# Signals by piece, a new order of small work, and two load queues in an encoder trunk with a mixture of experts

### Which function is being tuned?

```python
h = rms_norm(x, norm_mix)
xa, ba, ca, val_b, gate_b, uv_c, gate_logits = split(h @ w_in)       # 10 x 1024 columns
y_a = (ba * depthwise_conv(ca * xa, conv_a)) @ w_a_out                # 3 taps
y_b = silu(layer_norm(depthwise_conv(val_b * sigmoid(gate_b), conv_b))) @ w_b_out   # 31 taps
y_c = (u * (w_s applied to chunks of layer_norm(v) + b_s)) @ w_c_out  # u, v = split(gelu(uv_c))
x = x + (sum of sigmoid(gate_i) * y_i) @ w_o
h = rms_norm(x, norm_ffn)
# top-1 of 4 groups, in it the top-2 of 8 experts; 32 experts of 1024 -> 512 -> 1024
x = x + sum over the two experts of wgt * ((silu(h @ w1[e]) * (h @ w3[e])) @ w2[e])
out = rms_norm(x, norm_final)
```

### What does the change do?

- Start: each low piece of the first two pairs of weights (two of eight k each) has its own signal to TensorE, where a half had one. ScalarE converts the first weights before it waits for the parameters, and takes the squares of x after the conversions of the second pair began. VectorE forms all eight hp_lo before the sums of squares.
- Routing: the store indices (`row_y`), which wait for matmuls of their own, are computed after the table instead of before it. Every expert's count is taken as at least 1. Two matmuls whose result nobody reads follow the row matmuls on TensorE.
- Expert loop: the store indices of an item pair are copied at the start of its turn, not between the result and its store; the loop's first turn is written out.
- End: the second expert's results are loaded by ScalarE's queue, the first's by the sync queue.

```diff
+WARM_ROWS = 2
 # sync
             for t in range(TT):
-                for k in range(2):
-                    sp.dma_start(got[k][t][:, :], ys[k * T + t * P:k * T + (t + 1) * P, :]).then_inc(gathered[t], 16)
+                sp.dma_start(got[0][t][:, :], ys[t * P:(t + 1) * P, :]).then_inc(gathered[t], 16)
 # tensor
             for k in range(K):
                 pe.wait_ge(S["hp_lo_ready"], k + 1)
-                if k == 0:
-                    pe.wait_ge(S["w_half_ready"], 1)
-                elif k == K // 2:
+                if k == K - 2:
                     pe.wait_ge(S["w_lo_ready"], 1)
+                elif k % 2 == 0:
+                    pe.wait_ge(S["w_piece_ready"], k // 2 + 1)
...
-            pe.wait_ge(S["w_half_ready"], 2)
             for k in range(K):
-                if k == K // 2:
+                if k == K - 2:
                     pe.wait_ge(S["w_lo_ready"], 2)
+                elif k % 2 == 0:
+                    pe.wait_ge(S["w_piece_ready"], k // 2 + 4)
...
             last.then_inc(S["rows_ps"], 1)
+            for _ in range(WARM_ROWS):
+                nc.tensor.matmul(mm[0][1][:, :], ident, cst[:, 0:T], start=True, stop=True)
             pe.wait_ge(S["tab_ready"], 1)
 # scalar
+            first_half(0, 0)
             act.wait_ge(S["par_ld"], 16)
-            first_half(0, 0)
             plain(0)
             first_half(0, 1)
             plain(1)
-            square_x(0)
             plain(2)
-            square_x(1)
             plain(3)
             first_half(1, 0)
-            square_x(2)
+            square_x(0)
             first_half(1, 1)
-            square_x(3)
+            for c in range(1, K // 2):
+                square_x(c)
...
+            act.wait_ge(S["all_stored"], 1)
+            for t in range(TT):
+                act.dma_start(got[1][t][:, :], ys[T + t * P:T + (t + 1) * P, :]).then_inc(gathered[t], 16)
 # gpsimd
             for s in range(2):
-                for half, taken, done in ((0, S["w_hi_half"], S["w_half_ready"]), (1, S["w_hi_ready"], S["w_lo_ready"])):
+                for half, taken in ((0, S["w_hi_half"]), (1, S["w_hi_ready"])):
                     pool.wait_ge(taken, s + 1)
                     for k in (4 * half, 4 * half + 2):
-                        last = TTo(w_lo[s][:, :, k:k + 2, :], w_raw[s][:, :, k:k + 2, :],
-                                   w_hi[s][:, :, k:k + 2, :].bitcast(F32), ALU.subtract)
-                    last.then_inc(done, 1)
+                        TTo(w_lo[s][:, :, k:k + 2, :], w_raw[s][:, :, k:k + 2, :],
+                            w_hi[s][:, :, k:k + 2, :].bitcast(F32), ALU.subtract)\
+                            .then_inc(S["w_piece_ready"] if k < K - 2 else S["w_lo_ready"], 1)
...
+            def store_rows(i, s, stored):
+                if stored is not None:
+                    pool.wait_ge(y_st[s], stored)
+                nc.gpsimd.tensor_copy(item_rows[s][:, :], row_y[:, s, ds(i, 1)]).then_inc(S["y_rows"], 1)
+
             def store(i, s):
                 n = 2 * i + s
+                pool.wait_ge(S["y_rows"], n + 1)
                 pool.wait_ge(S["y_copied"], n + 1)
-                nc.gpsimd.tensor_copy(item_rows[s][:, :], row_y[:, s, ds(i, 1)]).then_inc(S["y_rows"], 1)
-                pool.wait_ge(S["y_rows"], n + 1)
                 pool.sem_inc(S["y_store"], 1)
...
-            with pool.Fori(0, pairs) as i:
+            pool.wait_ge(S["rows_ready"], 2)
+            store_rows(0, 0, None)
+            store_rows(0, 1, None)
+            fetch_pair(0 + 2)
+            store(0, 0)
+            store(0, 1)
+            with pool.Fori(1, pairs) as i:
+                store_rows(i, 0, 16 * i)
+                store_rows(i, 1, 16 * i)
                 fetch_pair(i + 2)
                 store(i, 0)
                 store(i, 1)
 # vector
+            for k in range(K):
+                dve.wait_ge(S["hp_hi_ready"], k + 1)
+                STT(hp_lo[:, k, :], xt[:, k, :], par[:, k, V_GM:V_GM + 1], hp_hi[:, k, :].bitcast(F32),
+                    ALU.mult, ALU.subtract).then_inc(S["hp_lo_ready"], 1)
             for c in range(K // 2):
-                for k in (2 * c, 2 * c + 1):
-                    dve.wait_ge(S["hp_hi_ready"], k + 1)
-                    STT(hp_lo[:, k, :], xt[:, k, :], par[:, k, V_GM:V_GM + 1], hp_hi[:, k, :].bitcast(F32),
-                        ALU.mult, ALU.subtract).then_inc(S["hp_lo_ready"], 1)
                 dve.wait_ge(S["xsq_ready"], c + 1)
                 TTo(xsq[:, 2 * c, :], xsq[:, 2 * c, :], xsq[:, 2 * c + 1, :], ALU.add).then_inc(S["xsq_sum"], 1)
...
-            step(TTo(cmp, over(count, [P, E, 8], 2), over(cst[:, C_THR:C_THR + 8], [P, E, 8], 1), ALU.is_gt))
+            step(STT(cmp, over(count, [P, E, 8], 2), 1.0, over(cst[:, C_THR:C_THR + 8], [P, E, 8], 1), ALU.max, ALU.is_gt))
...
-            dve.wait_ge(S["rows_ps"], 2)
-            step(STT(row_y[:, :, :].rearrange("p s i -> p (s i)"), mm[1][1][:, 0:2 * RUNS], 2.0,
-                     half_of[:, :, :].rearrange("p s i -> p (s i)"), ALU.mult, ALU.add))
             step(V.tensor_reduce(itemf[:, :], owner, AX.X, ALU.add))
...
             dve.sem_inc(S["tab_ready"], 1)
+            dve.wait_ge(S["rows_ps"], 2)
+            step(STT(row_y[:, :, :].rearrange("p s i -> p (s i)"), mm[1][1][:, 0:2 * RUNS], 2.0,
+                     half_of[:, :, :].rearrange("p s i -> p (s i)"), ALU.mult, ALU.add))
+            dve.sem_inc(S["rows_ready"], 1)
```

More of the change, by code:

```diff
@@ L234, in build @@
             y_ps y_copied x1T_ready x1_sq_ready x1_sq_summed lgT_ready wr_ld wr_scaled preset_done
-            both_added final_root first_added fin_ready out_done w_half_ready found_ready rows_ps
+            both_added final_root first_added fin_ready out_done w_piece_ready found_ready rows_ps
             rows_ready x_rows y_rows x_fetch y_store w_hi_half hp_hi_ready hp_lo_ready gate_scaled
```

### Where does the old version spend its time?

The page is one execution under the profiler, slowest core; times in us unless marked ns, Lnnn a source line. Parts: engine busy times, 40 slices in busy tenths (PEclk is TensorE's granted clock), DMA queues, the critical chain, the costliest instruction groups (busy, mean ns, idle before and its releaser), DMA issues.

```text
span 1194.8 us, 14559 instructions
## 1 busy us (share of the span) xinstructions
PE 1090.6 (91%) x4908; PEld 679.9 (57%) x4909; DVE 453.7 (38%) x703; ACT 286.8 (24%) x362; POOL 409.0 (34%) x382
## 2 busy tenths in 40 slices
PE   6999999999999999999999479979999977997880
PEld 4788888888788888888876323323333322332220
DVE  5999999454365235522211620100111100100005
ACT  5422232223354234423221301101111100110012
POOL 4544666455684355454451001111111101111110
PEclk8999999999999999999999679999999998999995
DMA  6122222222223132223256749999999999999955
GB/s 227 71 106 107 75 100 106 106 81 95 106 105 106 71 141 105 105 80 105 105 211 290 294 200 425 425 427 425 429 427 426 425 429 426 428 427 427 428 213 215
DMA packets 32331, 283.75 MB, mean 237 GB/s; under 512 B 6606, under 2 KB 6750, under 8 KB 12976
## 3 DMA queue, kind: packets, MB, share of 16 engines
q1 hardware_dynamic: 25856, 271.03, 55.8%
q0 software_dynamic: 6448, 12.36, 2.8%
HBM read 281.26 MB, written 13.63 MB: 247 GB/s over the span
## 4 chain that ended last, share of the span: by engine, by line
PE 72%; DMA 16%; DVE 4%; POOL 3%; issue 3%; ACT 0%; SPq 0%; POOLq 0%; DVEq 0%; ACTq 0%
PE mm L555 16%; DMA ew<-in_w 15%; PE mm L354 15%; PE mm L355 15%; PE mm L353 15%; PE mm L566 6%; POOL w_lo L860 2%; PE tr L540 1%; POOL sqv_sum L902 1%; PE st L547 1%; DMA xt<-in_xT 1%; PE st L471 1%; DVE x_tok L1398 1%; DMA got<-ys 1%; DVE hp_lo L1010 1%
## 5 line engine op out<-in xcount | busy, mean ns | idle before, releaser
L860 POOL TENSOR_TENSOR w_lo<-w_raw,w_hi 128x512 fp32r<-128x512 f32 x216 | 281.7, 1337 | 244.3 <-ACT w_hi L632 244.3
L555 PE MATMUL mm<-ew,xgT 128*64 128x512 f32 x1152 | 275.6, 623 | 42.5 <-DMA ew<-in_w 38.4
L353 PE MATMUL mm<-h_hi,w_hi 128*128 128x512 f32 x576 | 225.5, 391 | 0.0
L354 PE MATMUL mm<-h_lo,w_hi 128*128 128x512 f32 x576 | 224.3, 389 | 0.0
L355 PE MATMUL mm<-h_hi,w_lo 128*128 128x512 f32 x576 | 224.3, 389 | 0.0
L555 PEld LDWEIGHTS mm<-ew,xgT 128*64 128x64 f32 x1152 | 81.3, 142 | 208.8 <-issue 159.0
L1387 DVE TENSOR_TENSOR eup<-mm,esig 128x256 f32<-128x256 f32 x36 | 15.3, 424 | 410.5 <-ACT esig L812 410.5
L1080 DVE SCALAR_TENSOR_TENSOR tr<-zb_pad,par,tr 128x512 f32<-128x512 f32 x232 | 154.7, 739 | 0.0
L566 PE MATMUL mm<-ew,eactT 128*64 128x512 f32 x576 | 130.7, 595 | 1.0 <-ACT eactT L817 1.0
L632 ACT ACTIVATE w_hi<-w_raw 128x2048 fp32r<-128x2048 f32 x54 | 103.2, 1912 | 116.4 <-PE mm L355 109.1
L353 PEld LDWEIGHTS mm<-h_hi,w_hi 128*128 128x128 f32 x576 | 108.1, 188 | 23.4 <-issue 0.7
(11 more groups left out here) (260 smaller groups left out, 1200.2 us busy)
## 6 DMA issues: line engine op xcount, KB each, us to landing
ew<-in_w SPq DMA_DIRECT2D x96, 2048.0 KB, 29.3
w_raw<-in_stream SPq DMA_DIRECT2D x54, 1024.0 KB, 4.7
got<-ys SPq DMA_DIRECT2D x8, 512.0 KB, 7.2
w_raw<-in_stream SPq DMA_DIRECT2D x4, 512.0 KB, 8.9
xt<-in_xT SPq DMA_DIRECT2D x4, 512.0 KB, 8.4
x1T<-in_xT POOLq DMA_DIRECT2D x1, 2048.0 KB, 10.4
hs<-h SPq DMA_DIRECT2D x4, 512.0 KB, 5.2
out_dram<-x_tok SPq DMA_DIRECT2D x4, 512.0 KB, 2.6
```

Of the source, the lines that this page charges most:

```text
L353: nc.tensor.matmul(acc[:, :], w_hi[s][:, j, k, :], hi[:, k, :], start=(k == 0), stop=False)
L354: nc.tensor.matmul(acc[:, :], w_hi[s][:, j, k, :], lo[:, k, :], start=False, stop=False)
L555: last = nc.tensor.matmul(mm[s][0][j * SLOTS:(j + 1) * SLOTS, :], xgT[:, k, s * SLOTS:(s + 1) * SLOTS], ew13[w][:, k, j, :], start=(k == 0 ...
L860: last = TTo(w_lo[s][:, :, at_k, :], w_raw[s][:, :, at_k, :], w_hi[s][:, :, at_k, :].bitcast(F32), ALU.subtract)
```

### How long did it take before?

| | us |
|---|---|
| median of 3 runs (lowest to highest) | 1199.71 (1198.91 to 1199.8) |
| the profiled execution: time, span | 1196.72, 1194.8 |
| granted TensorE clock, mean share of full speed | 0.96 |
| busy: TensorE, VectorE, GpSimd, ScalarE | 1090.6, 453.7, 409.0, 286.8 |

### What happened to the run time?

New time over old: 0.993, so faster.

| | before | changed |
|---|---|---|
| median of 6 runs each, us | 1199.06 (1198.33 to 1199.8) | 1191.55 (1185.49 to 1192.13) |
| the profiled execution: time, span | 1196.72, 1194.8 | 1191.56, 1189.7 |

The ratio is 0.993, with a 95% interval of 0.9917 to 0.9944: faster, by 7.5 us between the medians. The two profiled executions differ less, by 5.1 us of span; the experiments show where the rest lies.

The account below looks back on a forecast made before the run. The prediction took the expert weights' stream, with the DMA engines busy from 709 to 1149 us, as the bound. Front, routing and end summed as 1199.7 - 4 - 4.5 - 1.5 = 1189.7 us, between 1186 and 1194.

Parts of the forecast that it names:

- the term for the clock in the routing: Routing: two added matmuls may warm TensorE's clock for the first expert's products, about 1.5 us more.
- the term for the end: Kernel's end: index copy now earlier than the last store, second token tile's loads issued sooner by a second queue; 1.5 us.
- the start of the mixer: Front: TensorE starts about 2.5 us sooner and loses about 2 us less in stalls; taken as 4 us.
- the end moves with the start of the stream: Expert weights, 709 to 1149 us: DMA engines always busy, so the end follows the stream's start and what follows its last load.
- Routing, 4.5 us: Routing up to the first expert's products: earlier table about 3 us, warmer clock about 1.5 us; taken as 4.5 us.
- 3 us for the table: Routing: the table of items no longer waits 2.87 us for matmuls only the store indices need; about 3 us.
- The way to a slower kernel: Expert loop: counts of at least 1 give empty experts items, 11 to 12 us each on TensorE; about 1203 us; slower: 0.03.

### Why was the prediction nearly right, and where a step missed?

The prediction was 1189.7 us, 10 us below before; measured were 1191.55, 7.5 us below, with an interval from 6.7 to 10.0 us. The mechanism held; the term for the clock in the routing and the term for the end were too large, and the start of the mixer came out as forecast partly by luck.

The main cause: the expert weights come through the DMA engines in one stream that takes 446.3 to 446.9 us in all eight traces, whatever was changed, so the kernel gains what is taken off ahead of that stream and behind it. The change took 3.9 us off the start of the mixer, about 3.6 us off the routing up to the first expert's product and 0.75 us off the end, 8.25 us in all, and 7.5 us came out in the medians. The 0.7 us between lie within what the first and the last product vary by from trace to trace with the clock (5.07 to 6.70 us from the first product's start to the stream, 3.65 to 6.62 for 16 matmuls of the last).

- **That the end moves with the start of the stream: right.** With the store indices put back ahead of the table of items the kernel took 1194.06 us; the stream began 3.2 us later, and the span was 3.0 us longer.
- **Start of the mixer, 4 us: right in sum, wrong in its parts.** The router's first matmul, which follows the mixer, came 3.92 us earlier, and none of it was lost on the way, though VectorE is busy for most of the next 230 us. But the signals to TensorE for each low piece of the first weights, one of three parts of that sum, bring next to nothing beside the early function table (without it they were not run): GpSimd had finished the first two pieces at 9.86 us, and TensorE waited until 10.46 for hp_lo, the low parts of x that VectorE forms. TensorE's first real matmul came 1.6 us sooner, where the prediction said 2.5; the way from it to the sums of squares became 2.3 us shorter, where it said 2; and nothing was kept back of it later, where it left room for half a us. That these misses cancel is luck. With the early function table alone the router began 2.75 us sooner, with the new order of the squares alone 2.76 us. The parts overlap, because both shorten one chain on VectorE, and either alone takes away the 1.70 us that TensorE waited for the last hp_lo. An addition of squares there took 1.79 us while GpSimd was splitting weights and 0.69 us once GpSimd was done; the early table ends GpSimd's work sooner, the new order moves the sums off the chain. The Trainium skill's page "SBUF — State Buffer", section "Who interferes with whom", says that a VectorE instruction with two inputs in SBUF contends with a GpSimd instruction that reads SBUF. These two durations agree with that. The table load took 1.28 us wherever it stood. The Trainium skill's page "ScalarE: Activation LUTs", section "What ACT_TABLE_LOAD costs", gives about 1283 ns for it, and the trace agrees.
- **Routing, 4.5 us: 3 us for the table right, 1.5 us for the clock wrong.** Moving the store indices behind the table is worth 3.1 us at the start of the first expert's product and 3.2 us at the stream (76.02 us from the router's first matmul to the stream with them ahead, 72.82 behind). The step that failed was that two added matmuls, whose result nobody reads, would warm TensorE's clock for the first expert's product, for 1.5 us. They warmed the row transposes (1.04 instead of 1.94 us), but behind these TensorE did nothing for 3.1 us and the product began at the lower clock, with 0.56 granted in its first 6.7 us. Without the pair (1192.49 us) the product began 0.6 us later: 0.9 us of quicker transposes, less 0.3 us by which the pair delays their start. With four more matmuls in that gap (1190.13 us) the product ran at the full clock from its start, and the stream began 2.9 us sooner. How long the cold stretch lasts differs from run to run: 48 matmuls took 11.85 to 13.47 us in the seven traces with the gap, 12.25 in that of before.
- **End, 1.5 us: half of it.** What lies behind the last product of newly loaded weights fell from 43.0 us (mean of 43.01, 43.21 and 42.83, three kernels with the old end) to 42.3 (mean of five with the new one). The 0.86 us between index copy and store were taken for a cost of the copy. With the indices copied long before, 0.84 us still lie between the result and its store, where there had been 1.22, so 0.4 us was to be had there. What the second queue brings is not settled: with one queue the second tile waited 0.59 and 0.73 us for its loads in two traces and not at all in a third, with two queues 0.17 us in the changed kernel's, and no run changes the queue alone.
- **The way to a slower kernel, an added item for every empty expert, did not come:** the first products' matmuls are 1152 as before, 32 for each item, so there are 36 items still.

The profiled executions show 5.1 us where the medians show 7.5. The sum of the spans is closed: 3.92 (mixer) + 2.45 (from the router to the stream, in this pair of traces) - 0.50 (stream) - 1.42 (last product) + 0.65 (rest) = 5.10. The profiled execution of before took 1196.72 us, 2.3 less than its median, and alone of eight had its last product at the full clock (3.65 us for 16 matmuls, 5.07 to 6.62 in the others) and the shortest way to the stream of the four kernels with the old place of the store indices (75.27, the others 75.89 to 76.45). That most of its other executions lacked this luck is the likely reading: of 33 of them three took 1196.8 us or less (1195.87, 1196.51, 1196.78) and the others 1198 or more. They were not traced, so it stays a reading. The single execution of the changed kernel at 1185.49 us was not traced either, and stays unexplained. The early table alone and the order of the squares alone each showed 0.9987 in time (down to 0.9977 and 0.9978), somewhat less than their 2.75 us in the trace; both had slower first and last products in their traces than the kernel before had in its own.

### What carries over to other kernels?

Where a late stage has a fixed length, look for the event that starts it, and count each microsecond ahead of it in full; a value that only a later stage needs should not stand ahead of that event on the same engine. Before adding up two repairs of one chain, ask whether each alone would remove the same wait: here 2.8 us and 2.8 us, each alone, gave 3.9 together. Work put in to warm TensorE must reach up to the matmuls that it is meant for; behind a gap, of 3.1 us here, the matmuls can start cold again.

### What did the runs show of the hardware that was not expected?

- An addition of two 128x512 float32 tiles on VectorE took 0.68 to 0.69 us with GpSimd idle or just done and 1.77 to 1.79 us beside GpSimd's subtractions; the 0.69 and the 1.79 are of the same place of the program.
- After 3.1 us without a matmul TensorE's product started at the lower clock, at 0.56 granted over 6.7 us; the same product behind a filled gap had 1.00, and was half done, when the next load of weights starts, after 3.7 us (688.44 to 692.18) instead of 6.6 (688.79 to 695.40).
- The last product had its first 16 matmuls in 3.65 us (granted clock 1.00) behind a wait for weights of 2.29 us, and in 5.07 to 6.62 us (0.55 to 0.72) behind waits of 4.0 us in the seven other traces: one such product makes up to 3 us of difference between two traces.
